# A recurrent stage re-ordered: decay terms by 40-row products, attention heads in pairs, one scan with resets

### What is the reference?

```python
proj = x @ w_in[l]
q_a, k_a, v_a, f_a, q_r, f_r, i_r, g_r = jnp.split(proj, SPLIT_POINTS, axis=-1)
logf_a = jax.nn.log_sigmoid((f_a + fox_f_bias[l]).astype(jnp.float32)).transpose(0, 2, 1)
o_a = _fox_attention(heads(q_a, 8), heads(k_a, 8), heads(v_a, 8), logf_a)
o_a = _rms_norm_heads(...)                         # with fox_norm_g
logf_r = jnp.logaddexp(jnp.log(lb), jnp.log1p(-lb) + jax.nn.log_sigmoid(f_r.astype(jnp.float32)))
k_r = -jnp.expm1(logf_r)
o_r = _hgrn2_chunked(heads(jax.nn.silu(q_r), 4), heads(k_r, 4), heads(i_r, 4), heads(logf_r, 4))
o_r = _rms_norm_heads(...) * jax.nn.silu(g_r.astype(jnp.float32))
mix = jnp.concatenate([o_a, o_r], axis=-1) @ w_o[l]

def _fox_attention(q, k, v, logf):
    c = jnp.cumsum(logf, axis=-1)
    s = jnp.einsum('bhqd,bhkd->bhqk', q * D ** -0.5, k) + c[..., :, None] - c[..., None, :]
    p = jax.nn.softmax(jnp.where(key_pos <= q_pos, s, -jnp.inf), axis=-1)
    return jnp.einsum('bhqk,bhkd->bhqd', p, v)

def _hgrn2_chunked(q, k, v, logf):                 # chunks of 64 tokens
    b = jnp.cumsum(logf_chunk, axis=-2)
    # scores[t,s] = sum_d q[t,d] k[s,d] exp(b[t,d] - b[s,d]) for s <= t
    # o = scores @ v + (q * exp(b)) @ state
    # state = exp(b_last) * state + (k * exp(b_last - b))^T v
```

### Which lines change?

- The decay terms reach the scores by products: one tensor (`fox_query`, `fox_key`) holds, for each head, rows of 8c and of ones in groups of 8 partitions that begin at 0, 32, 64 and 96, and a product of 40 rows (0 to 39 or 64 to 103) adds the terms of one head to PSUM ahead of its scores (`pe_bias`). VectorE then adds only a mask that all heads share. The transposes and copies of the old way go.
- The gate product uses the three-product form with a 128-column weight tile, which ScalarE and GpSimd prepare ahead of the stage; it reads the split activations, so GpSimd's sum of the two parts goes.
- The fox heads go in pairs (the pair methods that the neighbourhood attention already has), with two banks for their transposes where there was one.
- The 16 scans of 64 columns become one of 1024 whose multiplier is 0 at every 64th column; the 4 scans of the decay become one.
- The recurrence's inputs (f, q) are the first four units; the gates run in two parts; the read of the diagonal is moved behind that of the 64-column step and has semaphores of its own.
- The new order is given as text, with units of the projection cut into halves ("first", "second") between which other work stands. Gains of the norms are loaded earlier, into a part of the constants.

```diff
-        fox_bias = [T_flat[:, 384 * h:384 * (h + 1)] for h in range(5)] + \
-                   [XN[:, 0, 0:384], XN[:, 1, 0:384], XN[:, 1, 512:896]]
+        fox_key = T[:, 0:4, :]
+        fox_query = XN[:, 0, 0:S]
...
+                    if self.causal:
+                        pe.wait_ge(self.pt_lo_ready, 2 * j)
                 heads = (2 * j, 2 * j + 1)
+                if self.pe_bias is not None:
+                    self.pe_bias(pe, j, [PS[:, g % 2, :] for g in heads])
                 for tb, (at, n, _) in enumerate(self.spans()):
                     o = [PS[:, g % 2, at:at + n] for g in heads]
                     q = [self.q(g, tb) for g in heads]
                     k = [[z[:, 0:n] for z in self.k(g)] for g in heads]
                     for a in range(2):
-                        pe.matmul(o[a], q[a][0], k[a][0], start=True, stop=False)
+                        pe.matmul(o[a], q[a][0], k[a][0], start=self.pe_bias is None, stop=False, skip_group_check=True)
                     for a in range(2):
-                        pe.matmul(o[a], q[a][1], k[a][0], start=False, stop=False)
+                        pe.matmul(o[a], q[a][1], k[a][0], start=False, stop=False, skip_group_check=True)
                     for a in range(2):
-                        m = pe.matmul(o[a], q[a][0], k[a][1], start=False, stop=True)
+                        m = pe.matmul(o[a], q[a][0], k[a][1], start=False, stop=True, skip_group_check=True)
                 m.then_inc(self.scores, 2)
...
+                if self.causal:
+                    pe.wait_ge(self.exp_done, 2 * j + 2)
+                    for g in (2 * j, 2 * j + 1):
+                        self.pe_blocks(pe, g)
+                    return
...
+            def groups(self, w):
+                return w[:, :, :].rearrange("p k (g r) -> p k g r", g=4)[:, :, :, 0:8]
...
+            def pool_zero(self, pool):
+                pool.wait_ge(w_released, first_unit["ffn2_1"])
+                pool.memset(T_r[:, :, :].bitcast(F32), 0.0).then_inc(self.wf_zero, 1)
+                plink(pool, pool.memset(scan_keep, 1.0))
+                pool.memset(scan_keep.rearrange("p (c w) -> p c w", w=64)[:, :, 0:1], 0.0)
+            def act_wf(self, act):
+                act.wait_ge(self.wf_in, 16)
+                act.wait_ge(self.wf_zero, 1)
+                act.activation(self.groups(wf_hi), self.source(), ACT.Copy).then_inc(self.wf_hi, 1)
+            def pool_wf(self, pool):
+                pool.wait_ge(self.wf_hi, 1)
+                pool.tensor_tensor(self.groups(wf_lo), self.source(), self.groups(wf_hi).bitcast(F32),
+                                   ALU.subtract).then_inc(self.wf_lo, 1)
+                pool.memset(ones, 1.0).then_inc(self.scan_ready, 1)
             def pe_gates(self, pe):
-                pe.wait_ge(self.wf_in, 32)
-                pe.wait_ge(self.t_ready, 1)
+                pe.wait_ge(self.wf_lo, 1)
+                n_emb.ready(pe, 4)
                 for k in range(KC):
-                    m = pe.matmul(PS[0:8, 2, 0:S], wf[:, k, :], T[:, k, :], start=k == 0, stop=k == KC - 1)
+                    m = three(pe.matmul, PS[:, 2, 0:S], wf_hi[:, k, :], wf_lo[:, k, :], h_hi[:, k, :], h_lo[:, k, :],
+                              k == 0, k == KC - 1)
                 m.then_inc(self.f_done, 1)
             def act_z(self, act):
                 act.wait_ge(self.f_done, 1)
-                alink(act, act.activation(f_z, PS[0:8, 2, 0:S], ACT.Identity, bias=fbias[:, 0:1]))
+                act.wait_ge(self.bias_in, 16 * 4)
+                alink(act, act.activation(f_z, PS[:, 2, 0:S], ACT.Identity, bias=fbias[:, 0:1]))
             def dve_chain(self, dve):
                 dve.wait_ge(self.f_chain, 1)
+                dve.wait_ge(self.scan_ready, 1)
                 dlink(dve, dve.tensor_scalar(f_m, f_z, 0.0, None, ALU.min))
                 dlink(dve, dve.tensor_tensor(f_m, f_m, f_a, ALU.subtract))
-                for c in range(4):
-                    dlink(dve, dve.tensor_tensor_scan(f_c[:, c * 64:(c + 1) * 64], f_m[:, c * 64:(c + 1) * 64],
-                                                      zeros[0:8, :], 0.0 if c == 0 else f_c[:, c * 64 - 1:c * 64],
-                                                      ALU.add, ALU.add))
-                dlink(dve, dve.tensor_scalar(f_m, f_c, -8.0, None, ALU.mult))
-                dve.tensor_scalar(f_c, f_c, 8.0, None, ALU.mult).then_inc(self.c_ready, 1)
-            def pe_turn(self, pe):
-                pe.wait_ge(self.c_ready, 1)
-                for tb in range(TB):
-                    m = pe.transpose(PS[:, 2, tb * 8:(tb + 1) * 8], f_c[:, tb * P:(tb + 1) * P],
-                                     consts[0:8, C_IDENT:C_IDENT + 8])
-                m.then_inc(self.c_turned, 1)
-            def dve_turn(self, dve):
-                dve.wait_ge(self.c_turned, 1)
-                dve.tensor_copy(cq[:, :, :], PS[:, 2, 0:16].rearrange("p (t h) -> p t h", t=TB)).then_inc(self.cq_ready, 1)
-            def pe_wide(self, pe, pair):
-                if pair >= 2:
-                    pe.wait_ge(self.bias_done, pair - 1)
-                for a in range(2):
-                    m = pe.matmul(PS[:, pair % 2, a * S:(a + 1) * S], sel[:, 2 * pair + a, :], f_m, start=True, stop=True)
-                m.then_inc(self.c_wide, 1)
-            def dve_wide(self, dve, pair):
-                dve.wait_ge(self.cq_ready, 1)
-                dve.wait_ge(self.c_wide, pair + 1)
-                for a in range(2):
-                    h = 2 * pair + a
-                    for tb, (at, n) in enumerate(((0, P), (P, S))):
-                        m = dve.scalar_tensor_tensor(fox_bias[h][:, at:at + n], PS[:, pair % 2, a * S:a * S + n],
-                                                     cq[:, tb, h:h + 1], causal_mask[:, tb, 0:n], ALU.add, ALU.add)
-                m.then_inc(self.bias_done, 1)
+                dlink(dve, dve.tensor_tensor_scan(f_c, ones, f_m, 0.0, ALU.mult, ALU.add))
+                dve.tensor_scalar(fox_query, f_c, fox_col[2], fox_col[3], ALU.mult, ALU.add)
+                dlink(dve, dve.tensor_scalar(f_m, f_c, fox_col[0], fox_col[1], ALU.mult, ALU.add))
+                dve.tensor_tensor(fox_key, f_m.unsqueeze(1).to_broadcast([P, 4, S]),
+                                  fox_pick.unsqueeze(2).to_broadcast([P, 4, S]), ALU.mult).then_inc(self.bias_ready, 1)
+            def pe_bias(self, pe, j, o):
+                for tb, at in enumerate((0, S)):
+                    n = (tb + 1) * P
+                    for a in range(2):
+                        rows = slice(64 * a, 64 * a + 40)
+                        pe.matmul(o[a][:, at:at + n], fox_query[rows, tb * P:(tb + 1) * P], fox_key[rows, j, 0:n],
+                                  start=tb == 0, stop=False, skip_group_check=True)
...
-            def act_gates(self, act, fox):
-                act.activation(f_a, f_z, ACT.Abs)
-                self.proj.wait_read(act, 2)
-                alink(act, act.activation(hg_d, hg_f, ACT.Abs))
-                act.activation(f_a, f_a, ACT.Exp, scale=-1.0)
-                alink(act, act.activation(hg_d, hg_d, ACT.Exp, scale=-1.0))
+            def act_gates(self, act, fox, part):
+                self.proj.wait_read(act, part + 1)
+                f = slice(2 * part, 2 * part + 2)
+                alink(act, act.activation(hg_d[:, f], hg_f[:, f], ACT.Abs))
+                if part == 0:
+                    alink(act, act.activation(f_a, f_z, ACT.Abs))
+                    act.activation(f_a, f_a, ACT.Exp, scale=-1.0)
+                    act.activation(hg_d[:, f], hg_d[:, f], ACT.Exp, scale=-1.0)
+                    return
+                alink(act, act.activation(hg_d[:, f], hg_d[:, f], ACT.Exp, scale=-1.0))
+                act.activation(hg_d, hg_d, ACT.Ln, bias=1.0).then_inc(self.l_ready, 1)
                 act.activation(f_a, f_a, ACT.Ln, bias=1.0).then_inc(fox.f_chain, 1)
-                act.activation(hg_d, hg_d, ACT.Ln, bias=1.0).then_inc(self.l_ready, 1)
             def dve_gates(self, dve):
...
                 dve.wait_ge(self.l_ready, 1)
                 dve.tensor_tensor(hg_k, hg_k, hg_d, ALU.subtract).then_inc(self.k_arg, 1)
                 dlink(dve, dve.tensor_tensor(hg_b, hg_b, hg_d, ALU.subtract))
+                dve.wait_ge(fox.scan_ready, 1)
                 b = hg_b.rearrange("p h t -> p (h t)")
-                for c in range(16):
-                    m = dve.tensor_tensor_scan(b[:, c * 64:(c + 1) * 64], b[:, c * 64:(c + 1) * 64], zeros, 0.0,
-                                               ALU.add, ALU.add)
-                m.then_inc(self.b_ready, 1)
+                dve.tensor_tensor_scan(b, scan_keep, b, 0.0, ALU.mult, ALU.add).then_inc(self.b_ready, 1)
...
         rec_in = Proj("rec_in", io["w_in_2"][0], n_emb,
-                      [rec_feat(FR, 0, 6, 0, 12), rec_feat(FR, 1, 7, 0, 12),
-                       rec_feat(QA, 0, 6, 1, 0, fox_q_lo), rec_feat(KA, 0, 7, 2, 4, fox_k_lo),
```

(120 more changed lines are left out.)

123 lines of the change are left out of this document (60 added, 63 removed).

### What did one profiled run look like?

The page is one execution under the profiler, slowest core; times in us unless marked ns, Lnnn a source line. Parts: engine busy times, 40 slices in busy tenths (PEclk is TensorE's granted clock), DMA queues, the critical chain, the costliest instruction groups (busy, mean ns, idle before and its releaser), DMA issues.

```text
span 1429.1 us, 23033 instructions
## 1 busy us (share of the span) xinstructions
PE 1374.0 (96%) x9219; PEld 1262.1 (88%) x9219; DVE 924.1 (65%) x1254; ACT 663.4 (46%) x864; POOL 144.7 (10%) x124
## 2 busy tenths in 40 slices
PE   7999999899999999999999999999989898899996
PEld 7999987689999999999898899999878887899995
DVE  5555566778655576555667675555768547776667
ACT  6334353565334354443567664334354334445552
POOL 1100004008200000000025300000023201000000
PEclk9999999999999999999999999999999879999998
DMA  7655543315655546555453366555335224365550
GB/s 266 215 178 193 187 147 118 84 61 155 224 177 191 189 148 206 179 192 186 147 178 137 100 215 199 188 177 189 104 120 152 85 74 145 121 206 176 189 193 30
DMA packets 164309, 229.44 MB, mean 161 GB/s; under 512 B 3923, under 2 KB 133202, under 8 KB 164128
## 3 DMA queue, kind: packets, MB, share of 16 engines
q1 hardware_dynamic: 162064, 221.33, 47.5%
q0 software_dynamic: 2096, 7.36, 1.8%
q10 hardware_dynamic: 96, 0.02, 0.0%
HBM read 227.65 MB, written 1.05 MB: 160 GB/s over the span
## 4 chain that ended last, share of the span: by engine, by line
PE 87%; DVE 8%; ACT 2%; issue 2%; POOL 1%; DMA 0%; ACTq 0%; DVEq 0%
PE ps L341 27%; PE ps L342 26%; PE ps L343 26%; PE ps L1165 1%; PE ps L2048 1%; DVE w_lo L283 1%; PE ps L1846 1%; POOL p_sb L1253 1%; PE ps L526 1%; PE ps L383 0%; DVE h_lo L562 0%; ACT w_hi L275 0%; PE ps L384 0%; PE ps L385 0%; ACT h_hi L545 0%
## 5 line engine op out<-in xcount | busy, mean ns | idle before, releaser
L283 DVE TENSOR_TENSOR w_lo<-raw,w_hi 128x2048 fp32r<-128x2048 f32 x208 | 484.9, 2333 | 156.6 <-ACT w_hi L275 156.5
L341 PE MATMUL ps<-h_hi,w_hi 128*128 128x256 f32 x1904 | 541.5, 284 | 0.2 <-issue 0.2
L342 PE MATMUL ps<-h_hi,w_lo 128*128 128x256 f32 x1904 | 539.9, 284 | 0.0
L343 PE MATMUL ps<-h_lo,w_hi 128*128 128x256 f32 x1904 | 539.9, 284 | 0.0
L275 ACT ACTIVATE w_hi<-raw 128x2048 fp32r<-128x2048 f32 x208 | 397.0, 1911 | 275.4 <-PE ps L343 275.3
L341 PEld LDWEIGHTS ps<-h_hi,w_hi 128*128 128x128 f32 x1904 | 366.4, 192 | 3.6 <-issue 1.1
L342 PEld LDWEIGHTS ps<-h_hi,w_lo 128*128 128x128 f32 x1904 | 366.5, 192 | 1.8
L343 PEld LDWEIGHTS ps<-h_lo,w_hi 128*128 128x128 f32 x1904 | 366.4, 192 | 0.0
L341 PE MATMUL ps<-w_hi,gu_hi 128*128 128x512 f32 x400 | 156.2, 391 | 0.0
L342 PE MATMUL ps<-w_hi,gu_lo 128*128 128x512 f32 x400 | 156.2, 391 | 0.0
L343 PE MATMUL ps<-w_lo,gu_hi 128*128 128x512 f32 x400 | 155.6, 389 | 0.0
(11 more groups left out here) (305 smaller groups left out, 1584.6 us busy)
## 6 DMA issues: line engine op xcount, KB each, us to landing
raw<-in_ffn_w_up_dram SPq DMA_DIRECT2D x44, 1024.0 KB, 5.4
raw<-in_ffn_w_down_dram SPq DMA_DIRECT2D x44, 1024.0 KB, 4.9
raw<-in_ffn_w_gate_dram SPq DMA_DIRECT2D x43, 1024.0 KB, 5.4
raw<-in_w_up_dram SPq DMA_DIRECT2D x22, 1024.0 KB, 5.1
raw<-in_w_in_dram SPq DMA_DIRECT2D x14, 1024.0 KB, 5.3
raw<-in_odd_w_qkv_dram SPq DMA_DIRECT2D x12, 1024.0 KB, 5.1
raw<-in_w_down_dram SPq DMA_DIRECT2D x11, 1024.0 KB, 4.9
raw<-in_even_w_in_dram SPq DMA_DIRECT2D x6, 1024.0 KB, 5.0
```

What stands on the lines that cost most here:

```text
L283: dve.tensor_tensor(w_lo[slot][:, :], raw[slot][:, :], w_hi[slot][:, :].bitcast(F32), ALU.subtract).then_inc(w_lo_ready, 1)
L341: mm(o, ahi, bhi, start=first, stop=False)
L342: mm(o, alo, bhi, start=False, stop=False)
L343: return mm(o, ahi, blo, start=False, stop=last)
```

### How fast was the old version?

| | |
|---|---|
| time, median of 3 runs | 1431.92 us (1431.05 to 1431.92) |
| the profiled execution | 1430.9 us, its span 1429.1 us |
| busy share of the span | TensorE 96%, VectorE 65%, ScalarE 46%, GpSimd 10% |
| chain that ended last | TensorE 87%, VectorE 8%, ScalarE 2% |
| granted clock of TensorE, mean of the span | 0.977 |
| recurrent stage in the trace | about 1039 to 1212 us |

### What happened to the run time?

Run time went down by 1.6%.

| | before | after |
|---|---|---|
| time, median | 1431.49 us (4 runs, 1429.56 to 1431.92) | 1408.19 us (4 runs, 1405.49 to 1410.74) |
| ratio | | 0.984, 95% interval 0.9816 to 0.9863 |
| span of the profiled execution | 1429.1 us | 1409.0 us (the slowest of the four) |
| granted clock of TensorE, mean of the span | 0.977 | 0.985 |

What follows compares the result with a forecast made beforehand. TensorE was taken to pace the recurrent stage, its low clock costing most. Clock -12, scores -5, waits -5, new wait +2 gave -20 us, and 4 us more off around the tail: 1408 us, range 1391 to 1426.

Steps and rivals of the forecast that it cites:

- the clock: TensorE in the recurrent stage's second stretch (72 us at clock 0.76): about 12 us won back, at most 17.
- the scores: Score products in the recurrent stage: pairs cost 0.17 us each instead of 0.35, up to 8 us, of which 5 counted.
- the waits: TensorE's waits: 5 us off at turned decay and transposes, 2 us new in the recurrence, 4 us off around the tail.
- the decay terms: Row broadcasts of 4.0 us go; the 40-row products replacing them, 16 in pairs, cost about as much, 3 to 4 us.
- the gates: The gate product in the recurrent stage: a wash, no gain or loss counted.
- the halves of units: Units cut in two, halves between runs of small products, earlier decay, gates and levels: about 12 us of clock won back.
- the wait ahead of the transposes: TensorE's 3.3 us before the transposes: most disappears, 5 us together with the wait on the turned decay.
- The wait on the turned decay: TensorE's 3.2 us wait on the turned decay: disappears, 5 us together with most of that before the transposes.
- The new wait in the recurrence's chain: Recurrence's gates, scan and exponentials have three units of TensorE's work to hide behind instead of five: 2 us new wait.
- the tail: Smaller waits around the tail: 4 us more off.

### Why was the prediction right, and where its steps were not?

The kernel went from 1431.5 to 1408.2 us, and the prediction said 1408. Its direction and its largest term, the clock, held; several terms were made up otherwise than it said. That the sum came out within 0.2 us is luck. In the traces the clock gave 2.2 us less than forecast, the scores 1.0 and the waits 1.7 us less, the decay terms and the gates gave 2.5 us that the prediction had put at nothing, and the traced execution of the changed kernel is itself 2.6 us above the median.

**The main cause.** The recurrent stage takes 180.7 us instead of 202.3. Of these 21.6 us, 9.8 are the same products run at a higher granted clock (mean of the stage 0.94 instead of 0.89; from the first product of the recurrence's levels to the last of the levels and the attention, 0.93 instead of 0.74), 6.6 are cheaper scores, decay terms and gates (15.6 us down to 9.1), and 5.3 are shorter waits of TensorE (19.4 us down to 14.1). Weighted by the granted clock, the products of the first part come to 147.1 and 147.2 us, so that part is the clock. That the clock costs time here was also measured: with two waits of the changed kernel filled by products that nobody reads, the clock behind them rose from 0.72 and 0.57 to 1.00, the stage became 5.3 us shorter in the trace, and the kernel took 1404.4 us.

**Clock: size near, reason wrong.** The prediction expected 12 of at most 17 us from a window of 72 us at 0.76, and credited the halves of units put between the runs of small products. The clock gave 9.8 us. But the halves have no part in it that shows. TensorE's products lost 21.1 us to the low clock before and 10.2 us after the change (the time from each start to the next, times what the clock fell short of full); with whole units in the new order it is 10.3 us, and with the new operations in the old order 13.1 us. What brings most of the clock back is the new operations together: heads in pairs, a second bank for the transposes, the decay terms as products. Of these the second bank alone was taken away by itself: 14.9 us were lost then, and the clock of the levels and the attention was 0.88.

Filling the longest wait of that stretch in the kernel before gave only 3.4 us, because the clock fell again 8 us later. There no wait was needed for it: in the kernel before it fell at 1133.4 us of the trace, 10.9 us behind the last wait, while TensorE did products of a level and the scores and values of lone heads without a pause. In the changed kernel, every fall in the levels and the attention stands behind a wait (2.0 and 1.0 us). Which property of the paired products keeps the clock up within their strings stays open.

**Order and halves: they save waits.** With whole units in the new order the kernel took 1417.6 us, 9.4 us more, and TensorE's waits grew from 14.1 to 21.1 us. With the new operations in the old order it took 1420.1 us, 11.9 us more, with waits of 25.2 us. The prediction credited the halves with clock and put no time on waits that they save.

**The second bank: the step that was left out.** The prediction counted the wait ahead of the transposes as 3.3 us that would mostly go, and did not ask what two heads at a time need. With one bank for the transposes of both heads the changed kernel took 1422.8 us, 14.6 us more, and waited 9.0 us there. So without this bank the change would have been worth 8 us (ratio 0.9945), a third of what it is. The Trainium skill, in Perfetto Trace Analysis, section Matmuls, says that independent groups of products should rotate through PSUM banks, so that the reading of one overlaps the products of the next; the trace agrees, with four waits of 1.2 to 3.0 us where the transposes of both heads share a bank. The costs of the parts taken away one at a time (14.6, 11.9 and 9.4 us) add up to more than the gain; they overlap, as whole units are part of the old order too.

**Score products: 5 us forecast, 4.0 measured, and the price of one product misread.** The prediction divided the busy time of two groups, 0.35 us for a product of a lone head and 0.17 in pairs, and came to twice as fast and up to 8 us. From start to start, six products of a lone head took 0.88 to 0.95 us at full clock, 0.15 us each, and twelve of a pair 0.97 us, 0.08 each: the ratio is near, but both prices are half of what was read. Weighted by the clock, eight heads take 7.1 us alone and 3.9 in pairs, 3.2 us, and the rest of the 4.0 is the clock again. Alternating between the two heads is the smaller part of it: with the heads of a pair one after the other the scores took 5.0 us, and the kernel 1408.2 us, the same. The Trainium skill says in Perfetto Trace Analysis, section Identifying the Most-Contended Engine, that the busy share of products is not a good measure of how close a kernel is to roofline, because pipelined instructions look smaller in the trace. That busy time misleads shows here too: with the heads one after the other, one score group was busy 2.5 us instead of 1.3, and the kernel's time was the same.

**Decay terms and gates.** The broadcasts and transposes of the decay took 4.1 us, the 40-row products take 2.3; the prediction had 3 to 4 and called it even. The gate product went from 3.5 to 2.9 us, nearly even as forecast.

**Waits.** The wait on the turned decay (3.2 us) and those ahead of the transposes (4.1 us, now 1.0) went, 6.3 us against 5 forecast. The new wait in the recurrence's chain was forecast at 2 us. It is 6.0: 3.4 us for q's SiLU, for which ScalarE sat idle 3.3 us until VectorE had copied q, behind the decay chain; 2.0 ahead of the first level; 0.6 ahead of a unit. At the tail 4.6 us of waits went and 1.4 came, 3.3 against 4 forecast. Shorter waits elsewhere gave another 1.7 us. Together 5.3 us less, where the prediction had 7.

### What carries over to other kernels?

When heads or tiles are paired, pair the PSUM banks that their next step reads from as well, and price the change without them: here that one argument was worth 14.6 of 23 us. Where an engine whose granted clock varies runs strings of small products, sum the granted clock over the stretch first; it shows time that no row of waits names. And take the rate of pipelined products from start to start, not from the busy time of a group.

### What did the runs show of the hardware?

- In the kernel before, the granted clock fell from 1.00 to 0.50 at 1133.4 us of the trace, 10.9 us behind the last wait, while TensorE was busy without a pause with products of 64 to 256 columns, of a level and of lone heads; it was 0.50 for the next 13.6 us. A string of 9 us of small products without a wait stayed at 1.00 when heads went in pairs, in the kernel with the new operations in the old order.
- The same short wait was followed by a fall or not. In the changed kernel the clock was 0.53 in the next 2 us behind a wait of 1.0 us ahead of the attention's third transposes, and 0.71 behind two of 0.8 and 0.6 us just ahead of the recurrence's output. The same waits stood in the kernel with its two longer waits filled, and its clock was 1.00 from 1038 to 1198 us. So neither the length of a wait nor small products alone explain every fall.
- Nineteen products that nobody reads, put into waits, made a kernel 3.8 us shorter at the medians.
- A scan of 128 x 1024 with a multiplier of 0 at every 64th column took 2.29 us in one instruction, where 16 scans of 64 columns had taken 3.0 us together.
